# Two-layer encoder trunk on 8 cores: weights and caches stored by partition, loads of the first stage reordered, last projection in five slabs

**Trace summary.** How to read it: one execution, slowest core, us unless ns; L and a number is a source line. 1 busy time by engine, 2 the same in 40 slices (tenths; PEclk the granted TensorE clock), 3 DMA queues, 4 the chain that set the end, 5 groups by cost and what they waited for, 6 DMA issues and landing times.

```text
span 2447.8 us, 50486 instructions; the slowest of 8 cores (2434.7 to 2447.8 us)
## 1 busy us (share of the span) xinstructions
PE 2301.0 (94%) x17866; PEld 1588.4 (65%) x17866; DVE 660.9 (27%) x1296; ACT 817.3 (33%) x2207; POOL 538.5 (22%) x607
## 2 busy tenths in 40 slices
PE   4689999999999999999979999999999999999996
PEld 3565766657666676767644488887666666665665
DVE  3541111111112444444443410004322222210114
ACT  2326555465554434343451144442000000001111
POOL 1022333223332110201110011125333333310100
PEclk9899999999999999999989999999999999999998
DMA  8672646526465454746789346555665766548453
GB/s 169 170 137 40 95 62 87 73 40 95 59 90 69 59 86 62 96 71 89 100 126 216 112 78 75 70 64 73 94 78 70 95 82 83 69 91 159 60 79 147
DMA packets 308923, 224.64 MB, mean 92 GB/s; under 512 B 22864, under 2 KB 296656, under 8 KB 303056
## 3 DMA queue, kind: packets, MB, share of 16 engines
q0 software_dynamic: 266768, 142.67, 47.7%
q1 hardware_dynamic: 41344, 77.71, 10.2%
q10 hardware_dynamic: 576, 1.04, 0.2%
HBM read 327.28 MB, written 36.73 MB: 149 GB/s over the span
## 4 chain that ended last, share of the span: by engine, by line
PE 85%; ACT 4%; DMA 4%; issue 3%; DVE 2%; SPq 0%; DVEq 0%; POOL 0%; ACTq 0%; POOLq 0%
PE bank L1670 19%; PE bank L733 14%; PE bank L740 13%; PE bank L1606 10%; PE bank L1886 8%; PE bank L1391 5%; DMA arena<-w_out 2%; DMA arena<-xall 1%; PE bank L951 1%; PE bank L705 1%; PE bank L1026 1%; PE bank L1183 1%; PE bank L1033 1%; PE bank L1185 1%; PE bank L1109 1%
## 5 line engine op out<-in xcount | busy, mean ns | idle before, releaser
L1670 PE MATMUL bank<-arena 128*128 128x368 bf16 (+1 forms) x3072 | 477.6, 317 | 0.0
L740 PE MATMUL bank<-arena 128*128 128x256 bf16 (+3 forms) x3328 | 403.3, 276 | 27.3 <-DMA arena<-w_in 12.4
L1670 PEld LDWEIGHTS bank<-arena 128*128 128x128 bf16 x3072 | 297.9, 98 | 169.4 <-issue 0.2
L740 PEld LDWEIGHTS bank<-arena 128*128 128x128 bf16 (+1 forms) x3328 | 325.3, 100 | 89.7 <-issue 37.0
L733 PE MATMUL bank<-arena 128*128 128x368 bf16 (+2 forms) x2048 | 369.0, 334 | 0.2
L733 PEld LDWEIGHTS bank<-arena 128*128 128x128 bf16 x2048 | 198.1, 98 | 142.9 <-issue 5.6
L424 POOL DMA_DIRECT2D arena<-w_in x188 | 141.5, 771 | 579.4 <-PE bank L1606 301.6
L1886 PE MATMUL bank<-arena 128*128 128x384 bf16 (+3 forms) x1728 | 254.1, 310 | 4.7 <-DMA arena<-w_out 4.7
L1606 PE MATMUL bank<-arena 128*128 128x256 bf16 (+1 forms) x2304 | 256.8, 274 | 1.7 <-DVE arena L1436 1.7
L1606 PEld LDWEIGHTS bank<-arena 128*128 128x128 bf16 (+1 forms) x2304 | 227.1, 100 | 31.1 <-issue 7.3
L1886 PEld LDWEIGHTS bank<-arena 128*128 128x128 bf16 (+1 forms) x1728 | 159.1, 100 | 99.8 <-issue 10.5
(11 more groups left out here) (181 smaller groups left out, 2367.8 us busy)
## 6 DMA issues: line engine op xcount, KB each, us to landing
arena<-w_in POOLq DMA_DIRECT2D x320, 256.0 KB, 9.2
arena<-xall SPq DMA_DIRECT2D x24, 1024.0 KB, 6.5
arena<-w_out POOLq DMA_DIRECT2D x20, 768.0 KB, 18.7
arena<-csk POOLq DMA_DIRECT2D x16, 512.0 KB, 5.9
arena<-csv POOLq DMA_DIRECT2D x16, 512.0 KB, 8.7
arena<-cfk POOLq DMA_DIRECT2D x16, 512.0 KB, 6.3
arena<-cfv POOLq DMA_DIRECT2D x16, 512.0 KB, 7.9
arena<-w_out POOLq DMA_DIRECT2D x8, 1024.0 KB, 13.0
```

Source lines behind the costliest of these rows:

```text
L740: ins = pe.matmul(out=bk[0:rows, 0:264 if n == 1 else 256], lhsT=hT[:, c, t0:t0 + rows], rhs=w[:, c, :], start=(c == 0), stop=(c == 15))
L1670: ins = pe.matmul(out=o, lhsT=slab[:, k, wc], rhs=h1T[:, k, t0:t1], start=(k == 0), stop=(k == 15))
```

**Old kernel.**

- time, median of 3 (lowest, highest): 2450.79 us (2450.44, 2746.89)
- the profiled execution's time, its span: 2449.35 us, 2447.8 us
- spans of the 8 cores: 2434.7 to 2447.8 us
- busy: TensorE, VectorE, ScalarE, GpSimd: 94%, 27%, 33%, 22%
- GpSimd's DMA queue (weights, caches): 266768 packets, 142.67 MB, 47.7% of 16 engines
- SyncE's and ScalarE's DMA queue: 41344 packets, 77.71 MB, 10.2%
- first stage: TensorE's waits for `w_in`: 12.4 us in 8 waits
- first stage: its waits for normalised rows (L579): 35.8 us in 9 waits, 17.5 us the first
- attention: its longest kind of wait (L951, for ScalarE): 20.3 us in 24 waits
- last projection: its wait for `w_out`: 4.7 us in one wait, ending at 2221.3 us

**Reference program.**

```python
def rmsnorm(x, g): return x * rsqrt(mean(x * x) + 1e-6) * g
# D = 2048, 4 prompts x 2048 rows, 32 streams x 16 new rows (1024 cached), head 128
# layer 0: 8 forgetting heads + 8 stick-breaking heads
p = rmsnorm(h, norm0_g) @ w_in0                        # [2048, 8200]: q,k,v,gate twice, 8 forget logits
logf = log_sigmoid(p[..., 8192:8200] + b_forget)
fo = softmax(causal(q k^T * scale + F_q - F_k)) v      # F = cumsum(logf)
so = stick_breaking(q, k, v)                           # a = exp(log_sigmoid(z) + later sums of log_sigmoid(-z))
h = h + concat(fo * silu(fz), so * silu(sz)) @ w_out0  # [2048, 2048]
# layer 1: gated MLP
u, v, z = split(rmsnorm(h, norm1_g) @ w_in1)           # [2048, 12288]
v = layernorm(v, ln_g, ln_b)
mixed = causal(w_sp) @ v + b_sp                        # per chunk of 128 rows, 16 groups
h = h + (u * mixed * silu(z)) @ w_out1                 # [4096, 2048]
y = rmsnorm(h, final_g)
# outputs: y, k, v, logf of all new rows (per mixer), v of the running streams' rows
```

**Change tried.**

- `w_in0`, `w_in1`, `w_out0`, `w_out1` and the four caches are laid out on the host so that what one DMA brings to a partition is contiguous in DRAM (4 KB for a quarter slab, before four pieces of 1 KB; 8 KB for a cache load, before eight pieces). The forget columns are an input of their own, loaded in f32 and copied by GpSimd.
- GpSimd issues slab 1 and then slab 0 at the start; before, slab 0 came after the third normalised tile. Slabs 2, 3 and 4 and the first cache loads have new places. Only the identity of the constants is loaded first; the rest comes at step 7.
- Stores of the first group's keys and values are issued by ScalarE, after the eviction that it makes, instead of by SyncE.
- The last projection has slabs of 448, 384, 448, 320 and 448 columns. The `hp` columns of a slab are loaded when two tiles of the slab before are done (before: all at once). In the last slab each tile is summed and scaled at once, instead of one and two tiles behind.

```diff
-        def slab_load(pool, n, w_ap, col0, ncols):
+        def slab_load(pool, n, src):
...
             for q in range(4):
-                pool.dma_start(out=v[:, 4 * q:4 * q + 4, :], in_=src[:, 4 * q:4 * q + 4, col0:col0 + ncols]
-                               ).then_inc(s_slab[n % NSLAB][q], 16)
+                slab_quarter(pool, n, src, q)
+
+        def slab_quarter(pool, n, src, q):
+
+            v = slab_view(n, 16, 264 if n == 1 else 256)
+            pool.dma_start(out=v[:, 4 * q:4 * q + 4, 0:256], in_=src[:, 1024 * q:1024 * q + 1024].rearrange("p (c n) -> p c n", c=4)
+                           ).then_inc(s_slab[n % NSLAB][q], 16)
+
+        def load_first_slabs(pool):
+
             for q in range(4):
+                slab_quarter(pool, 1, w_in0[1], q)
+            for q in range(4):
+                slab_quarter(pool, 0, w_in0[0], q)
+            pool.wait_ge(s_wfl, 16)
+            pool.tensor_copy(out=slab_view(1, 16, 264)[:, :, 256:264], in_=wf32).then_inc(s_wf, 1)
...
-            if p == 4:
-                pool.wait_ge(s_xn, 3)
-                load_group_slab(pool, 0)
-            elif p == 8:
-                pool.wait_ge(s_xn, 7)
+            if p == 5:
+                pool.wait_ge(s_xn, 6)
                 load_group_slab(pool, 2)
-            elif p == 14:
-                pool.wait_ge(s_xn, 14)
+            elif p == 12:
+                pool.wait_ge(s_xn, 13)
                 load_group_slab(pool, 3)
+            elif p == 15:
+                pool.wait_ge(s_xn, 16)
+                load_group_slab(pool, 4)
                 load_cache_k(pool, 0)
...
                 act.activation(out=stg[n % 3][0:rows, :], in_=bk[0:rows, 0:256], func=AF.Copy).then_inc(s_ea, 1)
 
+                if g == 0:
+                    act.wait_ge(s_ea, ACT_EV[T])
+                    store_tile(act, T)
...
         def sp_tile(sp, T):
...
+            if T in OUT_NO and TILE[T][1]:
                 sp.wait_ge(s_ea, ACT_EV[T])
...
         def out1_cols(j):
-            return j * 384, min(384, D - j * 384)
+            return ((0, 448), (448, 384), (832, 448), (1280, 320), (1600, 448))[j]
...
-            for j in range(6):
+            for j in range(5):
                 c0, n = out1_cols(j)
+                if j:
+                    sp.wait_ge(s_o7, 9 * (j - 1) + 2)
                 for i in range(9):
                     rows = own_rows(i)
                     sp.dma_start(out=hpF[i][0:rows, c0:c0 + n], in_=hp_scr[i * 128:i * 128 + rows, c0:c0 + n]).then_inc(s_hpF[j], 16)
...
-                    if j == 5 and i >= 1:
-                        finish(i - 1)
-                    if j == 5 and i >= 2:
-                        scale(i - 2)
-            finish(8)
-            scale(7)
-            scale(8)
+                    if j == 4:
+                        finish(i)
+                        if i == 0:
+                            dve.wait_ge(s_gf, 16)
+                        scale(i)
```

More of the change, by code:

```diff
@@ L278, in build_program @@
     xall = din("xall", [NTOK, D])
-    ck = [din("cfk", [4096, 1024]), din("csk", [4096, 1024])]
-    cv = [din("cfv", [4096, 1024]), din("csv", [4096, 1024])]
+    ck = [din("cfk", [16, 128, 2048]), din("csk", [16, 128, 2048])]
+    cv = [din("cfv", [16, 128, 2048]), din("csv", [16, 128, 2048])]
     clf = din("clf", [4, 1024, 8])
[L282 to L285, removed]
+    w_in0 = din("w_in0", [32, 128, 4096])
+    w_forget = din("w_forget", [128, 128])
+    w_out0 = din("w_out0", [2, 4, 128, 4096])
+    w_in1 = din("w_in1", [48, 128, 4096])
+    w_out1 = din("w_out1", [128, 32 * D])
     gT_in = din("gT", [128, 48])
@@ L442, in load_group_slab @@
         def load_group_slab(pool, n):
[L443 to L445 removed]
+            slab_load(pool, n, w_in0[n])
         s_v1 = sem("v1_tile_made")
@@ L449, in build_program @@
         s_pt = sem("proj_tile_made")
-        s_wf = sem("forget_columns_landed")
+        s_wfl = sem("forget_columns_landed")
+        s_wf = sem("forget_columns_made")
         s_stage = sem("stage_joined")
@@ L472, in build_program @@
         ssq = rA.take([128, 32], F32)
+        wf32 = rA.take([128, 16, 8], F32)
         lg = rA.take([128, 17, 8], F32)
@@ L475, in build_program @@
         pair = rA.take([128, 8, 8], F32)
-        s_cst = sem("const_landed")
-        s_cst2 = sem("const_f32_landed")
+        s_cst = sem("identity_landed")
+        s_bf = sem("forget_bias_landed")
+        s_lnw = sem("layernorm_weights_landed")
+        s_cst2 = sem("const_landed")
         s_gT = sem("norm_weights_landed")
@@ L498, in act_constants @@
         def act_constants(act):
-            cv_ = cst.rearrange("p (a b) -> p a b", a=NCST)
-            act.dma_start(out=cst_f[:, 0:NBC + NHC, :], in_=cv_[:, 0:NBC + NHC, :]).then_inc(s_cst, 16)
+            act.dma_start(out=cst_f[:, B_ID, :], in_=cst[:, 0:128]).then_inc(s_cst, 16)
             act.dma_start(out=gT, in_=gT_in).then_inc(s_gT, 16)
-            act.dma_start(out=bfB, in_=bfg.partition_broadcast(128)).then_inc(s_gT, 16)
-            act.dma_start(out=lngbT, in_=lngb).then_inc(s_gT, 16)
+            act.dma_start(out=wf32.rearrange("p c n -> p (c n)"), in_=w_forget).then_inc(s_wfl, 16)
+            act.dma_start(out=bfB, in_=bfg.partition_broadcast(128)).then_inc(s_bf, 16)
         def sp_norm0(sp, p):
@@ L513, in sp_norm0 @@
                 sp.dma_start(out=xt[k % 3][0:rows, :], in_=xall[i * 128:i * 128 + rows, :]).then_inc(s_xt[k % 3], 16)
-            if p == 10:
-                sp.dma_start(out=cst_f[:, NBC + NHC:NCST, :],
-                             in_=cst.rearrange("p (a b) -> p a b", a=NCST)[:, NBC + NHC:NCST, :]).then_inc(s_cst2, 16)
+            if p == 7:
+                sp.dma_start(out=cst_f[:, 1:NCST, :], in_=cst[:, 128:].rearrange("p (a b) -> p a b", a=NCST - 1)).then_inc(s_cst2, 16)
+                sp.dma_start(out=lngbT, in_=lngb).then_inc(s_lnw, 16)
                 for b in range(4):
@@ L571, in dve_norm0 @@
                 dve.wait_ge(s_cst, 16)
-                dve.tensor_copy(out=cst_b, in_=cst_f[:, 0:NBC, :]).then_inc(s_cstb, 1)
-                dve.tensor_copy(out=cst_h, in_=cst_f[:, NBC:NBC + NHC, :])
+                dve.tensor_copy(out=ident_b, in_=cst_f[:, B_ID, :]).then_inc(s_cstb, 1)
             for k in ((0, 1) if p == 0 else (p + 1,)):
@@ L580, in dve_norm0 @@
                                   scalar2=None, op0=ALU.mult).then_inc(s_xn, 1)
+            if p == 12:
+                dve.wait_ge(s_cst2, 16)
+                dve.tensor_copy(out=cst_b[:, 1:NBC, :], in_=cst_f[:, 1:NBC, :])
+                dve.tensor_copy(out=cst_h, in_=cst_f[:, NBC:NBC + NHC, :])
             rows = tile_rows(NORM_ORDER[p])
@@ L583, in dve_norm0 @@
             if p == 0:
-                dve.wait_ge(s_gT, 48)
+                dve.wait_ge(s_gT, 16)
             for half in range(2):
@@ L610, in dve_forget @@
                 return
-            dve.wait_ge(s_cst2, 16)
+            dve.wait_ge(s_lnw, 16)
             dve.tensor_copy(out=ident_f, in_=cst_f[:, NBC + NHC + C_ID, :])
@@ L727, in pe_tile @@
             if n == 1 and i == 0:
-                pe.wait_ge(s_wf, 16)
+                pe.wait_ge(s_wf, 1)
             for c in range(16):
@@ L755, in dve_tile @@
                 if g == 0:
+                    if i == 0:
+                        dve.wait_ge(s_bf, 16)
                     dve.tensor_tensor(out=lg[0:rows, i, :], in0=bk[0:rows, 256:264], in1=bfB[0:rows, :], op=ALU.add
@@ L820, in act_tile, with store_tile @@
                 act.activation(out=stg[n % 3][0:rows, :], in_=bk[0:rows, 0:256], func=AF.Copy).then_inc(s_ea, 1)
-        def sp_tile(sp, T):
[L823 to L829, removed]
+                if g == 0:
+                    act.wait_ge(s_ea, ACT_EV[T])
+                    store_tile(act, T)
+        def store_tile(eng, T):
+            kind, g, hh, i = TILE[T]
+            n = OUT_NO[T]
+            rows = tile_rows(i)
+            m, h0 = GROUPS[g]
+            name = out_names[m][kind == "V"]
+            dst = okv[name][i * 128:(i + 1) * 128, :] if i < 8 else okv[name + "_s"]
+            eng.dma_start(out=dst[:, h0 * 128:h0 * 128 + 256], in_=stg[n % 3][0:rows, :]).then_inc(s_stg[n % 3], 16)
+        def sp_tile(sp, T):
+            if T in OUT_NO and TILE[T][1]:
                 sp.wait_ge(s_ea, ACT_EV[T])
-                sp.dma_start(out=dst[:, h0 * 128:h0 * 128 + 256], in_=stg[n % 3][0:rows, :]).then_inc(s_stg[n % 3], 16)
+                store_tile(sp, T)
         def wait_stream_done(eng, j):
@@ L841, in load_cache_k @@
                 pool.wait_ge(s_pt, CACHE_TILE[j - 1, 1] + 1)
-            pool.dma_start(out=Kc, in_=ck[m][b * 1024:(b + 1) * 1024, h0 * 128:h0 * 128 + 256].rearrange("(t p) n -> p t n", p=128)
+            pool.dma_start(out=Kc, in_=ck[m][2 * h0 + b].rearrange("p (t n) -> p t n", t=8)
                            ).then_inc(s_kc, 16)
@@ L849, in load_cache_v @@
                 wait_stream_done(pool, j - 1)
```

(72 more changed lines are left out.)

15 lines of the change are left out of this document (removed).

**Estimate beforehand.** The prediction took TensorE, busy for 94% of the span, to bound the kernel, so gains could come only at the two ends. Its terms, 16 + 4.7 + 7.5 + 1 = 29 us off 2450.8 us, gave 2421 us, range 2404 to 2436.

**After the run.** The kernel needs nearly the same time, 0.42% less.

| | before | changed |
|---|---|---|
| time, median (runs) | 2447.97 us (20) | 2437.4 us (20) |
| the profiled execution's span | 2447.8 us | 2435.3 us |

The ratio of changed to before is 0.9958, 95% interval 0.9938 to 0.9977: the kernel became 0.4% faster, 10.6 us by the medians. The forecast was 2421 us, range 2404 to 2436.

What follows compares the result with a forecast made beforehand.

Steps and rivals of the forecast that it cites:

- the wait for the second slab: Last projection: TensorE's 4.7 us wait should go, as token columns come slab by slab and the first slab is longer.
- VectorE's backlog: End of the last projection: VectorE trails TensorE by 19.4 us; with only the last tile remaining, 12 us, saving 7.5 us.
- fewer matmuls: Last projection: the new slab widths need fewer matmuls, saving some 1 us.
- The fear that the last slab of 448 columns would not land: Last projection: slab five, with only 38 us to land, comes 10 us late; part of the 2463 us case, no chance given.
- The first tile, 8 us: Start of the kernel: the first value tile, waiting for weights until 36.7 us, should come 8 us earlier.
- the load at 44.6 us: First stage: a token load held behind the first stores in SyncE's queue, though its buffer was free at about 17 us.
- The gaps from 50 to 150 us, 8 us: First stage: some 29 us of TensorE idle between 50 and 150 us with DMA not full; 8 us should be saved.
- the 16 us of the forecast for this stage: First stage: 8 us for the first value tile and 8 us of the later gaps.

**Why the prediction was right at the end and wrong at the beginning.**

**The main cause.** The change is faster by 0.4% because of the last projection alone: from its first matmul to the end the cores take 260.5 us instead of 274.1 us in the mean. With that part alone in the kernel before, the time was 2434.9 us, against 2437.4 us (2438.1 us in a second measurement) for the whole change. The first stage was meant to bring more and brought 1.5 us, mainly because the stores that were moved to ScalarE lengthened its loop: with the same stores issued after the next tile's normalisation the first stage took 157.8 instead of 165.4 us and the kernel 2428.8 us. With the stores back on SyncE the kernel took 2429.5 us, its first stage 161.2 us; there the gain came mostly from another side, the token loads that no longer ran beside the first weights (below).

**The last stage: right.** Forecast were 4.7 us from the wait for the second slab, 7.5 us from VectorE's backlog and 1 us from fewer matmuls, 13.2 us together; measured are 13.6 us. The parts shift, and that the sum fits so well is partly luck: the wait was 2.6 us in the mean of the cores, and 4.7 us only on the slowest; the time behind the start of the last weight load fell by 9.0 us, from 19.4 to 10.4 us, as the last store took about 5 us where 7 us were assumed. The fear that the last slab of 448 columns would not land within the 38 us of the one before was unfounded: TensorE had no wait for `w_out`.

**The first tile, 8 us: wrong.** The forecast took 36.7 us, when the first value tile got its last weights, from the page of the slowest core, and expected quicker weights and freer token loads to help together. In the mean of the eight cores VectorE took up the tile at 34.4 us before and at 33.2 us after (34.3 us in a second profile of the changed kernel). The two helps worked against each other. With the stores back on SyncE, and all else as in the changed kernel, the tile came at 27.4 us, 7.0 us before that of the kernel before: nearly the 8 us of the forecast. With the stores on ScalarE the fifth and sixth token loads start at 16.8 and 21.5 us, in the midst of the two first slabs, and these 5.8 us are lost again. The forecast also read the load at 44.6 us as the fourth; it was the fifth, its buffer had been free since about 20.5 us, and it landed before its tile was due on every core, so freeing that one had nothing to win. With the fourth load and all behind it held back until the first value and key tile were kept, the first value tile came at 24.5 instead of 33.9 us. The Trainium skill says in "DMA: Bandwidth & Descriptors", section "Issuing engines are not separate DMA queues", that DMAs started by different engines share the same 16 DMA engines and interleave; these runs agree, with 33.9 against 24.5 us. But the 9 us were not kept: the next value tile came at 45.2 instead of 46.9 us, for VectorE first scales the token tile that had been held.

**The gaps from 50 to 150 us, 8 us: this is the step that failed most.** The forecast read idle TensorE and DMA engines at 0.7 as room that freer loads would fill. What set the pace there was neither, but a loop through ScalarE, VectorE and TensorE, 7.4 us a tile, in which each tile's normalisation follows the evictions of an earlier one. The stores on ScalarE came into this loop, at a price that the forecast had put at nothing: 2.28 us from the first eviction to the next square instead of 0.84 us, a step of 9.0 us instead of 7.4 to 7.6 us, and 7.0 us behind the kernel before at the tenth tile. Between tiles 10 and 12 the changed kernel won 7.5 us back: before, a token load stood there behind two stores, the constants and four loads of cached forget values, and ScalarE waited 9.6 us for it on the slowest core; the change also moved those loads to an earlier step, and no run tells the two apart. So loss and gain cancelled. Freer token loads did pay where the loop was not lengthened: from the second value tile to the first attention window the kernel with late stores on ScalarE took 110.9 us, the one with the stores on SyncE 121.0 us. With the stores outside the loop the first attention window starts at 157.8 us instead of 165.4 us, and 9.1 us before that of the kernel before; even so it isn't the 16 us of the forecast for this stage.

The Trainium skill states in the same page, section "Anatomy of one DMA — SWDGE (gpsimd) path", that a semaphore wait happens on the issuing sequencer before the DMA is dispatched. This trace agrees for ScalarE's stores: the gap of 0.94 us before the second eviction stands behind the issue of the first store.

**The layout: little, as far as is known.** It cut the time that GpSimd's queue took of the DMA engines from 47.7% to 36.9%. With the old layout under the new orders the kernel took 2442.0 us (ratio 0.9944, against 0.9958 and 0.9925 in two measurements of the changed kernel), its last stage was the same 260.5 us, and its first stage was 2 to 3 us longer. By the times alone the difference isn't clear. What the layout, the new order of the first weights and the shorter load of constants each gave to the 7.0 us of the first tile was not taken apart.

**What stays open.** The middle, which the change hardly touches, took 2000.8 us before and 2003.3 us and 2005.5 us in the two profiles of the changed kernel. The five other kernels that were run lie between 2000.0 and 2005.2 us, whether with the old layout or the new. Part of the first stage's small gain may be lost there. The granted clock is a likely reason: in the changed kernel the core with the lowest mean granted clock over its span, 0.982, took 2010.2 us for the middle, the one with the highest, 0.989, 1999.4 us, and in its second profile the slowest middle, 2011.9 us, again goes with a clock of 0.982. No run shows that the change moved the clock.

**What to carry to other kernels.**

Before moving DMA issues to a compute engine, look whether that engine's next instruction stands in a loop that sets the pace: an issue with a wait on the engine's own result cost 0.7 us twice in each step here, and with the same issue some instructions later the step was 7.6 us, within 0.2 us of the kernel without it. Before setting a load free, ask what is on its way at that moment: here two token loads that nobody was waiting for yet put off the first weights by 5.8 us. Count merged rows of a timeline (x4) before calling a load the fourth. Idle engines and half-used DMA engines in a stage do not say that loads limit it; follow one tile around the loop, and read what each step waits for. In an eight-core profile take a stage's times from all cores, for the page shows the core where it was slowest.

**What the runs showed of the hardware.**

- A packet of GpSimd's queue (mostly casting loads) took 70 ns of a DMA engine before (266768 packets, 47.7% of 16 engines over 2447.8 us) and 225 ns in the new layout (63936, 36.9% over 2435.3 us), with four times the bytes in it: 535 B against 2231 B written, 7.6 against 9.9 GB/s of one engine. With the old layout under the new orders a packet took 76 ns (260544, 51.1% over 2436.8 us). So runs of 4 KB were some 30 to 40% faster per byte here than runs of 1 KB, with four times fewer packets.
- An early load isn't free: from about 3 to 30 us the DMA engines are 90% busy or more in most slices, and three token loads of 1 MB started at 13.8 to 21.9 us instead of 32 us put off the first value tile by 9.4 us (33.9 against 24.5 us). Two of them, started at 16.8 and 21.5 us instead of 34.6 and 42.1 us, put it off by 5.8 us (33.2 against 27.4 us).
- The four loads of cached forget values held SyncE's queue for 5.97 us in the kernel before and 11.64 us in the changed one, from the first issue to the end of the last, and the token load behind them started only then.
- Over eight cores that run the same program the first attention window of the kernel before started between 163.7 and 172.2 us; the last stage then differed little: from the start of the last weight load to the end the cores took 19.0 to 19.7 us.
